# Sliding attention: values of two heads issued together every second round, outputs a round later

### What does this kernel compute?

```python
s = jnp.einsum('bnqkgd,bnskd->bnkgqs', q, kb).astype(jnp.float32) * (SWA_HEAD_DIM ** -0.5)
s = jnp.where(valid[None, :, None, None], s, -jnp.inf)        # own block of 128 keys and the one before
mx = jnp.maximum(jnp.max(s, axis=-1, keepdims=True), sink)
e = jnp.exp(s - mx)
p = e / (jnp.sum(e, axis=-1, keepdims=True) + jnp.exp(sink - mx))
o = jnp.einsum('bnkgqs,bnskd->bnqkgd', p.astype(vb.dtype), vb)
return o.reshape(B, T, SWA_Q_HEADS * SWA_HEAD_DIM) @ w_out + b_out
```

### What was edited?

Values of heads 0 and 1, 2 and 3, and so on, are issued together, in the round of the odd head; the last two heads' values stand in the concatenation. VectorE's output of each head moves one round later. So that turned weights live longer, four heads of them are kept: heads 2 and 3 of each four in `prob_groups`, a buffer that earlier layers use and this one did not.

```diff
-        def swa_part(t, head, first, end):
-            start = 10 * P * (head % 2)
+        def swa_turned_part(head, first, end):
+            t, start = (prob_groups, probT_groups)[head // 2 % 2], SWA_START[TT] * (head % 2)
             return t[:, start + SWA_START[first]:start + SWA_START[end]]
...
-                    weights, kts = swa_part(probT_groups, head, qt, qt + 1), key_tiles("swa", qt)
+                    weights, kts = swa_turned_part(head, qt, qt + 1), key_tiles("swa", qt)
...
                 if head + 2 < SWA_HEADS:
                     for qt in (0, 1):
                         swa_scores(head + 2, qt)
-                swa_values(head)
+                if head % 2:
+                    swa_values(head - 1)
+                    swa_values(head)
                 swa_transposes(head + 1, 1)
...
                 turn(0)
                 turn(1)
+                swa_values(SWA_HEADS - 2)
                 swa_values(SWA_HEADS - 1)
                 turn(2)
...
                 act.wait_ge(swa_turned, 2 * head + half + 1)
-                if head >= 2:
-                    act.wait_ge(swa_valued, head - 1)
-                weights = swa_part(probT_groups, head, 2 * half, 2 * half + 2)
+                if head >= 4:
+                    act.wait_ge(swa_valued, head - 3)
+                weights = swa_turned_part(head, 2 * half, 2 * half + 2)
...
-                        if head >= 0:
-                            swa_output(head)
+                        if head >= 1:
+                            swa_output(head - 1)
...
+                    swa_output(SWA_HEADS - 1)
                     concat("scat", 2)
```

### What does the profiler show before the change?

How to read it: one execution, slowest core, us unless ns; L and a number is a source line. 1 busy time by engine, 2 the same in 40 slices (tenths; PEclk the granted TensorE clock), 3 DMA queues, 4 the chain that set the end, 5 groups by cost and what they waited for, 6 DMA issues and landing times.

```text
span 2387.5 us, 36404 instructions
## 1 busy us (share of the span) xinstructions
PE 2358.2 (99%) x13108; PEld 1949.4 (82%) x13108; DVE 894.1 (37%) x1802; ACT 1038.6 (44%) x1607; POOL 982.7 (41%) x497
## 2 busy tenths in 40 slices
PE   9999999999999999999999999999999999999999
PEld 6888888888878888888887878788888787888887
DVE  7975322211477742222115243421211884211212
ACT  7575444332346744443335434532332584432421
POOL 4822444444442234444443414544444414444442
PEclk9999999999999999999999999999999999999999
DMA  4311222233320022223332212223222202322231
GB/s 159 115 37 37 97 97 94 99 106 105 126 64 18 3 71 96 97 88 105 105 106 73 97 36 88 80 97 97 97 97 97 66 25 71 100 97 94 97 101 67
DMA packets 57882, 203.02 MB, mean 85 GB/s; under 512 B 7072, under 2 KB 7968, under 8 KB 57392
## 3 DMA queue, kind: packets, MB, share of 16 engines
q1 hardware_dynamic: 55440, 197.07, 25.1%
q10 hardware_dynamic: 2336, 4.50, 0.5%
HBM read 199.44 MB, written 2.10 MB: 84 GB/s over the span
## 4 chain that ended last, share of the span: by engine, by line
PE 71%; issue 15%; POOL 7%; DVE 4%; ACT 2%; DMA 0%; POOLq 0%; DVEq 0%; ACTq 0%; SPq 0%
PE bank L792 57%; POOL w_lo L633 7%; PE bank L1059 2%; PE bank L1042 2%; PE bank L1033 2%; DVE q_swa L2389 1%; PE bank L1567 1%; PE bank L1165 0%; PE bank L1152 0%; PE bank L1142 0%; DVE sqacc L2305 0%; PE bank L949 0%; PE bank L1548 0%; DMA w_raw<-in_weights 0%; POOL score L725 0%
## 5 line engine op out<-in xcount | busy, mean ns | idle before, releaser
L633 POOL TENSOR_TENSOR w_lo<-w_raw,w_hi 128x1024 fp32r<-128x1024 f32 x368 | 885.7, 2408 | 1208.2 <-ACT w_hi L1664 1196.4
L792 PE MATMUL bank<-h_hi,w_hi 128*128 128x512 f32 x1616 | 637.6, 395 | 4.9 <-ACT k_endT L1681 1.3
L792 PE MATMUL bank<-h_hi,w_lo 128*128 128x512 f32 x1616 | 629.2, 389 | 0.0
L792 PE MATMUL bank<-h_lo,w_hi 128*128 128x512 f32 x1616 | 629.1, 389 | 0.0
L1664 ACT ACTIVATE w_hi<-w_raw 128x1024 fp32r<-128x1024 f32 x368 | 386.8, 1051 | 243.2 <-PE bank L792 216.4
L792 PEld LDWEIGHTS bank<-h_hi,w_hi 128*128 128x128 f32 x1616 | 303.3, 188 | 78.6 <-issue 8.5
L792 PEld LDWEIGHTS bank<-h_lo,w_hi 128*128 128x128 f32 x1616 | 303.5, 188 | 63.7 <-issue 2.2
L792 PEld LDWEIGHTS bank<-h_hi,w_lo 128*128 128x128 f32 x1616 | 303.3, 188 | 63.8
L792 PE MATMUL bank<-mact_hi,w_hi 128*128 128x512 f32 x512 | 199.4, 389 | 0.0
L792 PE MATMUL bank<-mact_hi,w_lo 128*128 128x512 f32 x512 | 199.2, 389 | 0.0
L792 PE MATMUL bank<-mact_lo,w_hi 128*128 128x512 f32 x512 | 199.2, 389 | 0.0
(11 more groups left out here) (444 smaller groups left out, 3373.4 us busy)
## 6 DMA issues: line engine op xcount, KB each, us to landing
w_raw<-in_weights SPq DMA_DIRECT2D x368, 512.0 KB, 3.3
x<-in_xT SPq DMA_DIRECT2D x4, 256.0 KB, 7.0
x<-in_xT ACTq DMA_DIRECT2D x4, 256.0 KB, 7.1
memx<-in_memT SPq DMA_DIRECT2D x1, 1024.0 KB, 9.5
cmp_w1k<-in_cmp_w ACTq DMA_DIRECT2D x1, 1024.0 KB, 4.9
cmp_w1v<-in_cmp_w ACTq DMA_DIRECT2D x1, 1024.0 KB, 6.4
out<-x SPq DMA_DIRECT2D x4, 256.0 KB, 2.0
out<-x ACTq DMA_DIRECT2D x4, 256.0 KB, 2.1
```

The costliest lines, as they stand in the source:

```text
L633: nc.gpsimd.tensor_tensor(w_lo[:, t % RING, :], w_raw[:, t % RAW, :], w_hi[:, t % RING, :].bitcast(F32), ALU.subtract).then_inc(lo_ready, 1)
L792: r = nc.tensor.matmul(out, a, b, start=first and n == 0, stop=last and n == 2)
```

### How fast was the old version?

| | before |
|---|---|
| median of 3 runs, us | 2388.76 (2388.61 to 2389.5) |
| profiled execution, us | 2389.27 |
| its span, us | 2387.5 |
| mean granted clock of TensorE | 0.998 |
| TensorE busy | 2358.2 us, 99% |
| VectorE / ScalarE busy | 894.1 us, 37% / 1038.6 us, 44% |
| values of sliding attention (L1165), first and last start | 1921.2 and 1965.8 us |
| wait of VectorE in L2519 for values, 1915 to 1980 us | 3.8 us, 11 times |

### What did the forecast say?

TensorE was taken as the bound of settled rounds. Seven pairs at about 0.5 us make 3.5, less in the first ones, plus a few tenths in the tail: +3.2 us, to 2392.0 us, range 2389.0 to 2395.2.

### Faster or slower?

About level: a run takes 0.23% more time than it did.

| | before | after |
|---|---|---|
| median, us (10 runs of each) | 2388.99 | 2395.82 |
| lowest to highest, us | 2387.65 to 2392.82 | 2392.63 to 2398.03 |
| ratio, 95% interval | | 1.0023, 1.0015 to 1.0032 |
| profiled execution, us / its span, us | 2389.27 / 2387.5 | 2392.87 / 2391.1 |
| TensorE busy, us | 2358.2 | 2355.5 |

The kernel became slower. The two medians differ by 6.8 us; the ratio gives 0.0023 x 2388.99 = 5.5 us (3.6 to 7.6), and the text goes by it. The profiled execution alone shows a span only 3.6 us longer, because it reached the stage 0.83 us earlier and also ran somewhat shorter behind it. So the stage is measured by itself, from the start of the first transposes of head 0 to the first product of the concatenation: 1917.17 to 1967.68, 50.51 us, before; 1916.34 to 1972.11, 55.77 us, after. It grew by 5.26 us.

A forecast was written before the change was run, and what follows sets the result against it.

The forecast's parts named there:

- TensorE bounds the settled rounds: Settled rounds of sliding attention: the chain of waits runs through TensorE without a gap, 2.83 us a round.
- what follows carries the loss on: Behind the sliding-attention stage: TensorE products follow too, so a change in the stage reaches the end nearly whole.
- the uncovered wait is the price of pairing: Every second round, before second-half transposes: without values as cover, TensorE waits 0.5 us for exponentials.
- The size of the wait: Rounds without values: 1.77 us from scores' begin to end of exponentials, 1.27 us of TensorE work, so 0.5 us waiting.
- A second loss at the first-half transposes: Next first-half transposes: ScalarE's sink, copy and two more exponentials end late, costing some 0.15 us more.
- The saving of 0.15 a pair: Rounds without values: transposes cost 0.11 us each elsewhere, against four in 0.59 right behind values; saves some 0.15 us.
- A settled pair: Two settled rounds of sliding attention: net growth of about 0.5 us, 3.5 us over seven pairs.
- The first pairs: First pairs of rounds, which VectorE partly sets: they grow by less than the others; no size given.
- The tail: End of the stage: one more head's values, part of them in an existing wait, adds a few tenths of a us.
- The rival way: Early rounds freed by later VectorE outputs, 0.15 switches saved, ScalarE ahead under doubled values: about 2387 us; no separate chance.

### Why the prediction had the direction and not the size

The main cause of the slowdown is a wait of 0.5 to 0.7 us on TensorE in every second round. Moving an even head's values (0.97 us of work) out of its round leaves too little work between a head's scores and its second-half transposes, while VectorE takes the maxima of the scores just made and ScalarE their exponentials. What shows it is the stage, which is the stretch from the first transposes of head 0 to the first product of the concatenation. It took 50.51 us before and 55.77 after, and TensorE was busy for 47.5 us of it both times. With the values equally late but one head a round it took 50.96. Some 3.1 us of extra transposes put into just the rounds without values changed it by 0.03 us, while put into the other rounds they added 3.06.

The prediction was +3.2 us, to 2392.0, within 2389.0 to 2395.2; the stage showed +5.26 and the comparison of runs +5.5 (3.6 to 7.6). On the 2388.76 us that the prediction started from, the ratio of 1.0023 gives 2394.3 us, inside the range; the median as measured, 2395.82, is just above it. A change within 0.2% was held likeliest (0.72); the measured 0.23% (0.15 to 0.32) lies just beyond, on the side that was given 0.25, and does not decide between the two.

Point by point:

- That TensorE bounds the settled rounds, that what follows carries the loss on, and that the uncovered wait is the price of pairing: right.
- The size of the wait. This is the term that was mis-sized: 0.5 us was forecast and 0.68 measured, and the 0.5 is a difference of two numbers that were both too small. The prediction took 1.77 us from the scores' begin to the end of the exponentials, of which 0.3 us until the first maximum starts was an estimate, and subtracted 1.27 us of work left to TensorE. The trace has 0.67 us up to the maximum (scores at 1945.71, maximum at 1946.38), and the same 0.67 with extra transposes in these rounds (1948.02 to 1948.69). With the following 1.47 us, as predicted, and 0.05 to the transposes it makes 2.19. The work left fills not 1.27 us but 1.51 from the same start (1945.71 to 1947.22): the 1.27 is a sum of lengths in the chain of waits, which leave out overlaps, set against times taken from the timeline. So 2.19 - 1.51 = 0.68. The first error is 0.42 us, the second 0.24 the other way; that the forecast was off by only 0.18 is in part luck, and with the 0.67 alone put right the wait would have come out at 0.67 + 1.47 - 1.27 = 0.87. Both numbers could have been read beforehand, in the timeline of the kernel before, where the maximum of these scores starts at 1939.47 and the work left lasts from 1938.80 to 1940.31:

```profile
1938.80 0.36 PE L1142 MATMUL bank<-k_swa_hi,q_swa 128*128 128x256 f32 x1
...
1940.03 0.28 PE L1142 MATMUL bank<-k_swa_lo,q_swa 128*128 128x256 f32 x1
```

- Where the 0.67 us goes: the recorded end of the first pair of matmuls was 1945.91 + 0.28 = 1946.19, so 0.19 us of it came behind that end. The Trainium skill, page Perfetto Trace Analysis, section Tensor Engine Instruction, says that a matmul's recorded end is estimated and that the semaphore follows when PSUM has acknowledged the bytes; the 0.19 us agrees with that order, though no run here splits it.
- A second loss at the first-half transposes, put at 0.15 us, where ScalarE's exponentials of tiles 0 and 1 end late: right, 0.51 instead of 0.33, so 0.18.
- The saving of 0.15 a pair, expected at transposes no longer behind values: right size, wrong place, so luck. In the chain, transposes that start from idle took 0.66, not less than the 0.59 behind values; the timeline gives both 0.66, and the 0.07 is overlap with the values. The saving is in the values, 1.78 for two heads instead of 1.94. The Trainium skill, page TensorEngine Tiling (Array Packing), section Key Properties, says that a change of tiling mode drains TensorE; values (128x64 tiles) between transposes and scores (128x128) change it twice a head before, and twice a pair after. The 0.16 agrees with one such entry and exit saved, but no run here changed the mode alone.
- A settled pair thus grew by 0.78, where 0.5 was forecast; four of them make 3.13 us instead of 2.0. This is the largest part of the miss.
- The first pairs were expected to lose less since VectorE partly sets them: right for the three together, which lost 1.33 us where three settled pairs would lose 2.34, but not for the first, which lost 0.81. The second lost nothing because the kernel before already had a wait for exponentials of 1.07 us in it, in place of which now stand two of 0.54 and 0.44.
- The tail: "a few tenths" for the even head's values moved there, since part of them lay in a wait. The tail grew by 0.81. No wait took in any of the moved values; instead a longer wait took the place that they (head 14's) had left in the last round. Before and after, the last second-half transposes start 2.61 us behind those of head 14 (1960.95 to 1963.56 and 1964.57 to 1967.18). Before, values lay in between, and the wait was 0.18 us; after, it is 1.14. The first line is of the kernel before, the second of the kernel after:

```profile
1963.56 0.66 PE L1152 MATMUL bank<-ident,prob_swa 128*128 128x128 f32 x4 [0.18 <-ACT prob_swa L1851]
```

```profile
1967.18 0.66 PE L1152 MATMUL bank<-ident,prob_swa 128*128 128x128 f32 x4 [1.14 <-ACT prob_swa L1854]
```

  Behind that, two heads' values now take 1.81 us where one head's took 0.99, so 0.82 more.
- The rival way, outputs a round later freeing the early rounds and ScalarE running ahead: with only the later outputs and the longer buffers the stage took 50.44 us against 50.51. Later outputs alone freed nothing. With the values one head late as well, one head a round, the early rounds did gain 0.31 us (head 2 to head 4). ScalarE did not run ahead under the doubled values: it was done at 1945.12, before the values ended, and stood idle for 0.87 us, until its copy at 1945.99 could follow the transposes behind them. The program gives a reason, which no run tested by itself: there is one score bank for each query tile, and the next scores stand behind the doubled values in TensorE's order.

Sum: 0.81 + 0.0 + 0.52 + 3.13 + 0.81 = 5.27 us, the stage's growth within rounding.

### What carries over to other kernels?

Where a loop's engines are all nearly full (in the settled rounds before, 1938.40 to 1961.00, VectorE was busy for 19.21 and ScalarE for 19.74 of 22.60 us) and pass work in a circle, the piece of work between a request and its answer has two functions: its result, and its length as cover. Before moving it, measure the circle (here 2.19 us from scores to transposes) and what is left to fill it (1.51 us), both from the same view and the same start. Batching two such pieces saved 0.16 us here and opened a wait of 0.68 us. Take the hand-over between engines from the trace, from start to start, rather than from the modelled ends of matmuls.

### What did the runs show that was not expected?

Transposes that start from idle are not cheaper than those behind values of another tile shape: four take 0.66 us in the timeline both times, and 0.60 in the middle of 128x128 work (the extra ones in the odd rounds). In the chain of waits the same three are 0.66, 0.59 and 0.44; what is missing there, 0.07 and 0.16 us, is overlap with the work ahead of them. The doubled number of kept heads and outputs one round later, tried together, moved the stage by 0.07 us.
